# Stick-breaking attention: one clamp for both exponentials, one product for both weights, and a pipeline one iteration longer

**Trace summary.** The page is one execution under the profiler, slowest core; times in us unless marked ns, Lnnn a source line. Parts: engine busy times, 40 slices in busy tenths (PEclk is TensorE's granted clock), DMA queues, the critical chain, the costliest instruction groups (busy, mean ns, idle before and its releaser), DMA issues.

```text
span 2638.7 us, 41489 instructions; the slowest of 8 cores (2629.3 to 2638.7 us)
## 1 busy us (share of the span) xinstructions
PE 2023.1 (77%) x11117; PEld 847.6 (32%) x11298; DVE 1865.7 (71%) x3134; ACT 1755.5 (67%) x2445; POOL 365.3 (14%) x398
## 2 busy tenths in 40 slices
PE   2899888887475766667766766667998599999993
PEld 1444444443121222212221221213444244444441
DVE  1599999998685888898889889895445703434355
ACT  1588888886686999999999999995224442111132
POOL 4122222222100000000000000000110033333321
PEclk8899999998687999999999999998999899999996
DMA  8343333323119111111111111101843432332226
GB/s 158 110 120 120 97 100 112 113 88 53 41 48 184 45 41 41 37 41 37 41 41 36 37 41 37 41 25 33 100 37 100 159 54 36 47 47 33 33 73 183
DMA packets 133761, 185.99 MB, mean 70 GB/s; under 512 B 56608, under 2 KB 91424, under 8 KB 131488
## 3 DMA queue, kind: packets, MB, share of 16 engines
q1 hardware_dynamic: 85936, 148.46, 19.5%
q0 software_dynamic: 47600, 34.87, 10.5%
HBM read 169.91 MB, written 48.26 MB: 83 GB/s over the span
## 4 chain that ended last, share of the span: by engine, by line
PE 33%; ACT 21%; DVE 20%; issue 16%; DMA 6%; SPq 1%; POOL 1%; DVEq 1%; ACTq 1%; POOLq 0%
ACT sb_e L994 11%; PE big L1357 8%; PE big L1370 8%; DVE sb_uc L563 5%; PE big L1208 4%; ACT sb_lb L1002 3%; DMA y_own<-sb_xty 3%; ACT sb_ab L1010 2%; PE big L923 2%; DVE sb_rr L657 2%; DVE sb_t L1025 2%; DMA sb_W<-w_in 2%; PE big L355 1%; PE pe L355 1%; DVE sb_uc L559 1%
## 5 line engine op out<-in xcount | busy, mean ns | idle before, releaser
L994 ACT ACTIVATE sb_e<-big 128x1024 bf16<-128x1024 f32 (+3 forms) x650 | 617.2, 1100 | 79.0 <-PE big L928 70.9
L1436 DVE TENSOR_TENSOR sb_facc<-sb_facc,big 128x512 f32<-128x512 f32 x238 | 161.9, 687 | 291.5 <-PE big L1370 291.3
L1002 ACT ACTIVATE sb_lb<-sb_pp 128x1024 bf16<-128x1024 bf16 (+3 forms) x325 | 367.8, 1132 | 0.3 <-DVE sb_pp L1030 0.3
L1010 ACT ACTIVATE sb_ab<-big 128x1024 bf16<-128x1024 f32 (+3 forms) x325 | 355.3, 1093 | 15.1 <-PE big L939 6.5
L923 PE MATMUL big<-sb_QT_all,sb_kv 64*128 64x512 bf16 (+3 forms) x1280 | 248.8, 381 | 132.0 <-ACT sb_e L994 81.4
L1394 ACT ACTIVATE sb_rl<-big 128x512 f32<-128x512 f32 (+1 forms) x160 | 84.8, 533 | 331.3 <-PE big L1357 321.0
L978 PE MATMUL po<-sb_w,sb_kv 128*64 128x512 bf16 (+3 forms) x1280 | 188.9, 373 | 80.1 <-DVE sb_OT_all L1054 40.0
L939 PE MATMUL big<-sb_lb,sb_ntri 128*128 128x512 bf16 (+3 forms) x621 | 179.1, 369 | 90.7 <-ACT sb_lb L1002 87.6
L1025 DVE TENSOR_TENSOR sb_t<-sb_fb,sb_e 128x1024 bf16<-128x1024 bf16 (+3 forms) x325 | 199.4, 614 | 35.6 <-DVE sb_e L1021 2.3
L1030 DVE TENSOR_TENSOR sb_pp<-sb_t,sb_e 128x1024 bf16<-128x1024 bf16 (+3 forms) x325 | 199.3, 613 | 34.1 <-DVE sb_t L1025 0.5
L951 PE MATMUL big<-sb_lb,sb_nutri 128*128 128x512 bf16 (+3 forms) x585 | 166.5, 365 | 73.1 <-ACT sb_ab L1010 71.4
(11 more groups left out here) (176 smaller groups left out, 3260.1 us busy)
## 6 DMA issues: line engine op xcount, KB each, us to landing
sb_kv<-KV_d SPq DMA_DIRECT2D x160, 256.0 KB, 2.6
sb_xT<-xT SPq DMA_DIRECT2D x16, 2048.0 KB, 11.7
KV_d<-sb_kvc SPq DMA_DIRECT2D x32, 512.0 KB, 4.0
X_d<-sb_x1s SPq DMA_DIRECT2D x17, 512.0 KB, 3.8
sb_xty<-X_d SPq DMA_DIRECT2D x17, 512.0 KB, 4.3
sb_xt<-xown SPq DMA_DIRECT2D x16, 512.0 KB, 4.8
y_own<-sb_xty SPq DMA_DIRECT2D x16, 512.0 KB, 5.1
sb_W<-w_in POOLq DMA_DIRECT2D x40, 128.0 KB, 29.0
```

The source lines that it names most:

```text
L994: A.activation(out=dst[:, :, lo:512], in_=ZZ[:, g, :, lo:512], func=AF.Exp).then_inc(a_e.h, a_e.up((n, g)))
L1002: A.activation(out=lb[n % 2][:, :, lo:512], in_=pp[n % 2][:, :, lo:512], func=AF.Ln, bias=1.0).then_inc(a_l.h, a_l.up(n))
L1010: A.activation(out=ab[n % 2][:, :, lo:512], in_=XX[:, :, lo:512], func=AF.Exp).then_inc(a_x.h, a_x.up(n))
```

**Starting point.**

- time, median of 3: 2636.35 us (2635.93 to 2638.07)
- the profiled execution: time, span: 2640.03 us, 2638.7 us
- busy in the span: TensorE, VectorE, ScalarE: 77%, 71%, 67%
- busy from 1300 to 1500 us: TensorE, VectorE, ScalarE: 137.18, 177.35, 192.88 us
- exponentials of scores (L994), idle before them in the whole span: 79.0 us, 70.9 of it until TensorE's L928
- attention, first and last first-factor instruction (L1015): 692.8 to 1806.9 us

**Computes.**

```python
z = einsum("bqhd,bkhd->bhqk", q, k) * (HEAD_DIM ** -0.5)
log_keep = where(causal, log_sigmoid(-z), 0.0)
rev = cumsum(log_keep, axis=3, reverse=True)
after = concatenate([rev[..., 1:], zeros_like(rev[..., :1])], axis=-1)
w = where(causal, exp(log_sigmoid(z) + after), 0.0)
o = einsum("bhqk,bkhd->bqhd", w, v)
```

**Change tried.** One buffer `ee` with five slots holds both exponentials. One clamp bounds both in place, and the factor 1+e0 is a separate addition. The product (1+e0)e1 is written over e1, so that one product with a broadcast stick makes both weights. Running sum, stick, logarithm and weights come one iteration later, and VectorE's operations of neighbouring units are interleaved.

```diff
-        e0 = [sb(es2, f"e0_{i}", [128, 2, 512], BF16) for i in range(4)]
-        e1 = [sb(es2, f"e1_{i}", [128, 2, 512], BF16) for i in range(2)]
+        ee = [sb(es2, f"ee{i}", [128, 2, 2, 512], BF16) for i in range(5)]
         fb = [sb(es2, f"fb{i}", [128, 2, 512], BF16) for i in range(2)]
-        t1 = [sb(es2, f"t1_{i}", [128, 2, 512], BF16) for i in range(3)]
         pp = [sb(es2, f"pp{i}", [128, 2, 512], BF16) for i in range(2)]
         lb = [sb(es2, f"lb{i}", [128, 2, 512], BF16) for i in range(2)]
         ab = [sb(es2, f"ab{i}", [128, 2, 512], BF16) for i in range(2)]
-        w0 = [sb(es2, f"w0_{i}", [128, 2, 512], BF16) for i in range(2)]
-        w1 = [sb(es2, f"w1_{i}", [128, 2, 512], BF16) for i in range(2)]
+        ww = [sb(es2, f"ww{i}", [128, 2, 2, 512], BF16) for i in range(2)]
...
             A.wait_ge(p_z.h, p_z.at((n, g)))
-            if g == 0:
-                if n >= 4:
-                    A.wait_ge(v_w.h, v_w.at((n - 4, 0)))
-                dst = e0[n % 4]
-            else:
-                if n >= 2:
-                    A.wait_ge(v_t.h, v_t.at(n - 2))
-                dst = e1[n % 2]
-            A.activation(out=dst[:, :, lo:512], in_=ZZ[:, g, :, lo:512], func=AF.Exp).then_inc(a_e.h, a_e.up((n, g)))
+            if n >= 5:
+                A.wait_ge(v_w.h, v_w.at(n - 5))
+            A.activation(out=ee[n % 5][:, g, :, lo:512], in_=ZZ[:, g, :, lo:512], func=AF.Exp).then_inc(a_e.h, a_e.up((n, g)))
...
-        def dve_first(n):
+        def dve_bound(n):
             lo = first_column(n)
-            V.wait_ge(a_e.h, a_e.at((n, 0)))
-            V.tensor_scalar(out=fb[n % 2][:, :, lo:512], in0=e0[n % 4][:, :, lo:512], scalar1=CLAMP, scalar2=1.0,
-                            op0=ALU.min, op1=ALU.add).then_inc(v_f.h, v_f.up(n))
+            e = ee[n % 5]
+            V.wait_ge(a_e.h, a_e.at((n, 1)))
+            V.tensor_scalar(out=e[:, :, :, lo:512], in0=e[:, :, :, lo:512], scalar1=CLAMP, scalar2=None,
+                            op0=ALU.min).then_inc(v_c.h, v_c.up(n))
+        def dve_keep(n):
+            lo = first_column(n)
+            V.wait_ge(v_c.h, v_c.at(n))
+            if n >= 2:
+                V.wait_ge(v_t.h, v_t.at(n - 2))
+            V.tensor_scalar(out=fb[n % 2][:, :, lo:512], in0=ee[n % 5][:, 0, :, lo:512], scalar1=1.0, scalar2=None,
+                            op0=ALU.add).then_inc(v_f.h, v_f.up(n))
+        def dve_second(n):
+            lo = first_column(n)
+            e = ee[n % 5]
+            V.wait_ge(v_f.h, v_f.at(n))
+            V.tensor_tensor(out=e[:, 1, :, lo:512], in0=fb[n % 2][:, :, lo:512], in1=e[:, 1, :, lo:512],
+                            op=ALU.mult).then_inc(v_t.h, v_t.up(n))
 
         def dve_pair(n):
             lo = first_column(n)
-            V.wait_ge(a_e.h, a_e.at((n, 1)))
-            V.tensor_scalar(out=e1[n % 2][:, :, lo:512], in0=e1[n % 2][:, :, lo:512], scalar1=CLAMP, scalar2=None,
-                            op0=ALU.min).then_inc(v_c.h, v_c.up(n))
-            V.wait_ge(v_f.h, v_f.at(n))
-            V.wait_ge(v_c.h, v_c.at(n))
-            V.tensor_tensor(out=t1[n % 3][:, :, lo:512], in0=fb[n % 2][:, :, lo:512], in1=e1[n % 2][:, :, lo:512],
-                            op=ALU.mult).then_inc(v_t.h, v_t.up(n))
+            e = ee[n % 5]
             if n >= 2:
                 V.wait_ge(a_l.h, a_l.at(n - 2))
             V.wait_ge(v_t.h, v_t.at(n))
-            V.tensor_tensor(out=pp[n % 2][:, :, lo:512], in0=t1[n % 3][:, :, lo:512], in1=e0[n % 4][:, :, lo:512],
+            V.tensor_tensor(out=pp[n % 2][:, :, lo:512], in0=e[:, 1, :, lo:512], in1=e[:, 0, :, lo:512],
                             op=ALU.add).then_inc(v_p.h, v_p.up(n))
 
         def dve_weights(n):
...
             V.wait_ge(a_x.h, a_x.at(n))
             if n >= 2:
                 V.wait_ge(p_o.h, p_o.at(n - 2))
-            V.tensor_tensor(out=w0[n % 2][:, :, lo:512], in0=e0[n % 4][:, :, lo:512], in1=ab[n % 2][:, :, lo:512],
-                            op=ALU.mult).then_inc(v_w.h, v_w.up((n, 0)))
-            V.tensor_tensor(out=w1[n % 2][:, :, lo:512], in0=t1[n % 3][:, :, lo:512], in1=ab[n % 2][:, :, lo:512],
-                            op=ALU.mult).then_inc(v_w.h, v_w.up((n, 1)))
+            stick = ab[n % 2][:, :, lo:512].unsqueeze(1).broadcast_to([128, 2, 2, 512 - lo])
+            V.tensor_tensor(out=ww[n % 2][:, :, :, lo:512], in0=ee[n % 5][:, :, :, lo:512], in1=stick, op=ALU.mult).then_inc(
+                v_w.h, v_w.up(n))
...
         def pe_attention():
-            for n in range(-1, NU + 3):
-                if 0 <= n - 2 < NU:
-                    pe_sums(n - 2)
+            for n in range(-1, NU + 5):
+                if 0 <= n - 3 < NU:
+                    pe_sums(n - 3)
                 if n + 1 < NU:
                     pe_scores(n + 1, 0)
-                if 0 <= n - 3 < NU:
-                    pe_values(n - 3)
+                if 0 <= n - 4 < NU:
+                    pe_values(n - 4)
                 if n + 1 < NU:
                     pe_scores(n + 1, 1)
-                if 0 <= n - 2 < NU:
-                    pe_rest(n - 2)
+                if 0 <= n - 3 < NU:
+                    pe_rest(n - 3)
 
         def act_attention():
-            for n in range(NU + 2):
+            for n in range(NU + 4):
                 if n < NU:
                     act_scores(n, 0)
                     act_scores(n, 1)
+                if 0 <= n - 3 < NU:
+                    act_sticks(n - 3)
                 if 0 <= n - 2 < NU:
-                    act_sticks(n - 2)
-                if 0 <= n - 1 < NU:
-                    act_logs(n - 1)
+                    act_logs(n - 2)
 
         def dve_attention():
-            for n in range(NU + 4):
+            for n in range(NU + 4 + 1):
                 if n < NU:
-                    dve_first(n)
-                    dve_pair(n)
-                if 0 <= n - 2 < NU:
-                    dve_weights(n - 2)
+                    dve_bound(n)
+                if 0 <= n - 3 < NU:
+                    dve_weights(n - 3)
                 if 0 <= n - 4 < NU:
                     dve_output(n - 4)
+                if n < NU:
+                    dve_keep(n)
+                if 0 <= n - 1 < NU:
+                    dve_pair(n - 1)
+                if n < NU:
+                    dve_second(n)
```

More of the change, by code:

```diff
@@ L957, in pe_values @@
             lo = first_column(n)
-            T.wait_ge(v_w.h, v_w.at((n, 1)))
+            T.wait_ge(v_w.h, v_w.at(n))
             if is_first(n) and r:
                 T.wait_ge(v_ot.h, v_ot.at(r - 1))
-            for g, w in ((0, w0), (1, w1)):
+            for g in range(2):
                 if runs[r] == "sample":
@@ L970, in pe_values @@
                                 v = (vnew[:, s, g, h * 64:(h + 1) * 64] if t == 4 else cvb[:, s, t, g, h * 64:(h + 1) * 64])
-                                ins = T.matmul(OB[h2 * 64:h2 * 64 + 64, q0:q0 + 64], lhsT=v, rhs=w[n % 2][:, h2, q0:q0 + 64],
+                                ins = T.matmul(OB[h2 * 64:h2 * 64 + 64, q0:q0 + 64], lhsT=v, rhs=ww[n % 2][:, g, h2, q0:q0 + 64],
                                                start=t == 4 and g == 0 and q0 == 0, stop=t == 0 and g == 1,
@@ L978, in pe_values @@
                         ins = T.matmul(OB[h2 * 64:h2 * 64 + 64, lo:512], lhsT=kv[l % NKV][:, 1, v0:v0 + 64],
-                                       rhs=w[n % 2][:, h2, lo:512], start=is_first(n) and g == 0, stop=is_last(n) and g == 1,
+                                       rhs=ww[n % 2][:, g, h2, lo:512], start=is_first(n) and g == 0, stop=is_last(n) and g == 1,
                                        skip_group_check=True)
@@ L1008, in act_sticks @@
             if n >= 2:
-                A.wait_ge(v_w.h, v_w.at((n - 2, 1)))
+                A.wait_ge(v_w.h, v_w.at(n - 2))
             A.activation(out=ab[n % 2][:, :, lo:512], in_=XX[:, :, lo:512], func=AF.Exp).then_inc(a_x.h, a_x.up(n))
-        def dve_first(n):
+        def dve_bound(n):
             lo = first_column(n)
-            V.wait_ge(a_e.h, a_e.at((n, 0)))
-            V.tensor_scalar(out=fb[n % 2][:, :, lo:512], in0=e0[n % 4][:, :, lo:512], scalar1=CLAMP, scalar2=1.0,
-                            op0=ALU.min, op1=ALU.add).then_inc(v_f.h, v_f.up(n))
+            e = ee[n % 5]
[15 more added lines that the diff above has]
+                            op=ALU.mult).then_inc(v_t.h, v_t.up(n))
         def dve_pair(n):
             lo = first_column(n)
-            V.wait_ge(a_e.h, a_e.at((n, 1)))
-            V.tensor_scalar(out=e1[n % 2][:, :, lo:512], in0=e1[n % 2][:, :, lo:512], scalar1=CLAMP, scalar2=None,
-                            op0=ALU.min).then_inc(v_c.h, v_c.up(n))
-            V.wait_ge(v_f.h, v_f.at(n))
-            V.wait_ge(v_c.h, v_c.at(n))
-            V.tensor_tensor(out=t1[n % 3][:, :, lo:512], in0=fb[n % 2][:, :, lo:512], in1=e1[n % 2][:, :, lo:512],
-                            op=ALU.mult).then_inc(v_t.h, v_t.up(n))
+            e = ee[n % 5]
```

**Estimate beforehand.** The prediction took ScalarE to bound full-width attention units, with the gain at run boundaries. Its sum was 2636 - 36 (copy wait) + 4 (filling, draining) + 1 (loads) - 3 (narrow units) = 2602 us, range 2588 to 2622.

**Effect.** Change in run time: -1.2%.

The changed kernel takes 2604.43 us (median of 4, 2603.38 to 2605.79), beside 2637.1 us for the kernel before on the same chip: a ratio of 0.9877, with a 95% interval of 0.9859 to 0.9894, so 32.7 us less.

The account below looks back on a forecast made before the run.

Parts of the forecast that it names:

- ScalarE paces the full units: Full-width attention units: four ScalarE activations repeat every 3.66 us without idle, so 229 of 325 units keep their pace.
- VectorE would need about 3.3 us a unit: Full-width units: clamp 0.61, add 0.34, product and sum 0.60 each, joined weights 1.13 us, together 3.3, under 3.66.
- 36 of the 40 us behind the copy: Run boundaries: TensorE's wait for VectorE's output copy, 40.0 us, near 2.5 at each of 16; about 36 us regained.
- a whole iteration before TensorE wants it: Run boundaries: with values an iteration later and the copy still at n-4, the copy comes one iteration ahead of need.
- The two deductions: Costs set against the gain: about 4 us for one more iteration of pipeline, perhaps 1 us for later key buffers.
- Filling and draining: Ends of the attention pipeline: one more iteration of filling and draining costs about 4 us.
- The loads: Where cache loads crowd the queues: key buffers released one unit later cost perhaps 1 us.
- VectorE's slack would return some 3 us in narrow units: Narrow attention units: slack on VectorE may give back some 3 us.
- The way to a slower end: Joined product loses its fast rate: about 2.4 us for 1.2, VectorE 4.5 us a unit, near 2800 us; chance 9%.
- pays for: VectorE, full-width units: no operation waiting for the one directly ahead offsets the larger clamp; worth nothing by itself off the path.

**Why the prediction was right.**

The whole gain is a wait at run boundaries that is gone. Before, VectorE copied a finished run's output out of its PSUM bank behind all six operations of an iteration, in the very iteration in which TensorE wanted to write the next run's first values product there. TensorE stood 2.68 us at the boundary at 745 us, 44.4 us over 16 boundaries, with the next scores queued behind it, and ScalarE, which paces the attention, ran dry. ScalarE's idle time before its exponentials of scores, its logarithms and its exponentials of sums fell from 94.4 to 60.3 us together with the change, and the attention became 34.4 us shorter. A second PSUM bank for the outputs, added alone to the kernel before, gave a ratio of 0.9861 (0.9816 to 0.9905), no worse than the change's own 0.9877 (0.9859 to 0.9894). The runs line up by that idle time:

| kernel | TensorE idle for the copy, us | ScalarE idle, the same three groups, us | ratio to before |
|---|---|---|---|
| before | 44.4 | 94.4 | 1 |
| before, two output banks | 0 | 58.0 | 0.9861 |
| changed | 0.4 | 60.3 | 0.9877 |
| before, copy first in its iteration | 13.1 | 61.7 | 0.9865 |
| changed, with VectorE's six operations of before | 0.8 | 57.5 | 0.9859 |
| changed, copy one iteration later | 33.2 | 80.2 | 0.9932 |
| changed, copy one iteration later and last in it | 50.7 | 97.7 | 1.0011 |

Point by point:

- That ScalarE paces the full units and that they would not change: right. Its pair of exponentials starts every 3.66 us before and after.
- That VectorE would need about 3.3 us a unit and stay under that: right. From the starts in the changed kernel it is 3.39 us (1.14 + 0.33 + 0.61 + 0.62, and 0.69 for the clamp), and it stands 0.28 us. Putting back the six separate operations on the new pipeline measured 2605.2 us, the same time.
- That 36 of the 40 us behind the copy would be taken back: right in kind and near in size. The wait went to 0.4 us, and ScalarE's idle time until the scores with their mask (L928 before, L925 after) from 70.9 to 36.5 us, 34.4 less. The 40.0 us were the wait of 15 boundaries, not of 16; with the last one, 4.4 us before the sample streams, it was 44.4.
- That the copy would come "a whole iteration before TensorE wants it": too generous. An iteration of distance in the program order left no distance in time. At 14 of 16 boundaries the product still started 0.15 us after the copy's end, as it had when it waited. The forecast needed only that the wait ends before ScalarE runs dry, and that came true, at TensorE with nothing to spare: with the copy one iteration later the wait was 1.96 us and about half of the gain was gone.
- The two deductions were badly sized, in opposite ways. Filling and draining was set at 4 us. Draining, from the end of the last exponential of scores to the last copy, grew from 11.1 to 12.6 us, by 1.5; filling shows no price, since the first exponential of full width came 11.4 us after the first of all before and 10.4 us after it in the changed kernel. The loads were set at 1 us, because key buffers come free one unit later. In the one stretch in which the key loads are behind, while the sample caches and the inputs of later stages are fetched too (the DMA engines were busy for 84% and 99% of the two 40 us stretches from 780 us in the kernel before), ScalarE stood 22.22 us in the changed kernel against 18.17 before. The earlier boundaries had brought the kernel there 11.4 us sooner (823.06 against 834.43 us), and it left 7.3 us sooner (845.28 against 852.60), so 4.1 us of the gain were given back to the loads. The buffers are not the reason: the kernel before with a second output bank, where they come free as before, stood 22.68 us there, 4.5 more than before. These loads come forward less than the kernel does, whatever frees the buffers.
- That VectorE's slack would return some 3 us in narrow units: not seen. There the new order added a wait instead. ScalarE's idle time before its logarithms went from 0.3 to 8.7 us, about 0.45 us at each boundary, while that before its exponentials fell by 42.2 us, against 36.6 with the second bank alone. In all three groups the changed kernel ends with 60.3 us and the second bank alone with 58.0.
- So the sum came out near, 32.7 us less against 34 forecast, and in part by luck. ScalarE's waits at the 16 boundaries were 41.2 us in the kernel before, 5.2 more than the term of 36, and the draining cost 2.5 us less than its term. Against that the loads took 3 us more than theirs, and in place of a return of 3 us came 8.4 us of waits before the logarithms, in part made good by shorter ones elsewhere.
- The way to a slower end, a broadcast factor that slows the joined product, did not come. The product of 2048 took 1.23 us, and the next operation started 1.14 us after it, where in the kernel before two of 1024 took 1.21 from start to start (1507.07 to 1508.28 us). The Trainium skill, "VectorE: DVE Perf Modes", section "What auto-detection actually checks", states that the doubled rate needs 16-bit tensors with a step of one element. By that rule a factor repeated along an outer dimension keeps the rate, and the trace agrees.
- VectorE's order, with the offsets that go with it, was worth more than I had said. The prediction held it for a small matter that no operation waits any more for the one directly ahead, and that this "pays for" the longer clamp. With the new operations in the old order and at the old offsets the kernel took 2732.8 us, 3.45% more than before, and VectorE paced it at 3.93 us a unit.

**What to carry to other kernels.**

Where one accumulator is handed from one run of work to the next, look for the engine that empties it and ask how many operations stand ahead of the copy in that engine's program order, and which work is queued behind the wait. In the kernel before, moving that copy to the head of its iteration measured 2605.0 us, all that the larger rewrite brought (2604.4 us). Distance in the program order is not distance in time: look in the trace at how long before its reader the copy ends. In the changed kernel it was 0.15 us, and one iteration less cost about half of the gain. A wait counts only by what of it reaches the pacing engine: 0.81 us at TensorE left 0.33 us at ScalarE, 2.68 us left 2.59.

**What the runs showed of the hardware.**

- A VectorE operation that waits for the one directly ahead of it starts 0.79 to 0.80 us after a 1024-wide bf16 product; one that does not starts after 0.60 to 0.61 us (1501.98 to 1502.78 and 1502.78 to 1503.38 us in the kernel before). The Trainium skill, "VectorE: DVE Perf Modes", section "The DRAIN you can't avoid", says of its own series of copies that a semaphore after each costs nothing extra. In this kernel every VectorE operation raises a semaphore, whether or not the next one waits for it, and the 0.19 us come with the wait on the operation directly ahead; for this kernel the measurement decides.
- ScalarE's records lengthen while its pace does not. In the kernel before, the exponential of the running sum took 1.02 us by its record at 855.85 us, after a long wait, and 1.69 us at 1559.53 us, far into a run, while a full unit's four activations took 3.66 us from start to start all the while (878 to 903 us and 1528 to 1558 us). The mean of 1100 ns says little; the distance of the starts, about 0.9 us, is the price.
- After the 2.68 us wait in the kernel before, the pair of 384-column score products took 0.50 us (745.53 us), where the pair ahead of it had taken 0.34 us (741.94 us). The granted clock of 740 to 780 us was 0.74 before and 0.91 in the changed kernel, so part of each stretch ran at 1.2 GHz and the rest at 2.4. How much of the gain is this clock and how much the wait itself was not separated.
